# A stage that rests on another engine opens a pair's slot in the table of steps

## The edit

`front_loads` builds the same steps with a helper `stage`, which notes the number of each stage's first step in a set, `fresh`. `place_steps` stops filling a slot where the next step is in that set, unless it is the slot's first. Room that is left is carried over as before, up to one pair's worth. The generators of the engines, and their waits, are the same.

```diff
-        def norm_loads(g):
-            yield from [(0.1, 0.1)] * (g.nb + 7)
-            yield from [(1.5, 2.0)] * (2 * g.nb)
...
-            head = [*norm_loads(g), *[light] * 5, *[(mm, op / 4)] * (4 * CC * ng), *[light] * 5]
-            steps = head + [(mm, tap)] * (2 * CC * ng) + [light] * 5
-            steps += [(2.2, tap / 2 + 0.7)] * (4 * nb) + [(0.1, 0.5)] * 12 + [(0.8, tap + 0.9)] * (2 * nb) + [light] * 5
-            steps += [(mm, tap + op / 3)] * (3 * KC * ng) + [light] * 5 + [(0.2, 0.6)] * 19
-            steps += [(mm, 2 * op / 3)] * (3 * KC * ng) + [light] * 7 + [(2.2, 0.43)] * (8 * nb) + [light] * 3
-            steps += [*norm_loads(g), *[light] * 5, *[(1.4, 0.1)] * (2 * nb), *[light] * 3]
+            steps, fresh = [], set()
+
+            def stage(*loads, chain=5):
+
+                fresh.add(len(steps))
+                steps.extend(loads)
+                steps.extend([light] * chain)
+
+            def norm():
+                stage(*[light] * (nb + 8), chain=0)
+                stage(*[(1.5, 2.0)] * (2 * nb), chain=4)
+
+            norm()
+            stage(*[(mm, op / 4)] * (4 * CC * ng))
+            head = len(steps)
+            stage(*[(mm, tap)] * (2 * CC * ng))
+            stage(*[(2.2, tap / 2 + 0.7)] * (4 * nb), *[(0.1, 0.5)] * 12, chain=0)
+            stage(*[(0.8, tap + 0.9)] * (2 * nb))
+            stage(*[(mm, tap + op / 3)] * (3 * KC * ng))
+            stage(*[(0.2, 0.6)] * (ng + 6), chain=0)
+            stage(*[(0.2, 0.6)] * 4, chain=0)
+            stage(*[(0.2, 0.6)] * (9 - ng), chain=0)
+            stage(*[(mm, 2 * op / 3)] * (3 * KC * ng))
+            stage(light, light, chain=0)
+            stage(*[(2.2, 0.43)] * (8 * nb), chain=3)
+            norm()
+            stage(*[(1.4, 0.1)] * (2 * nb), chain=3)
             per = 2 * ng + 1
             top = 1.7 * g.nf / per
             q = 2 * mm * ng / per
-            steps += [(q, 0.1)] * (3 * per) + [(q, top)] * (per * (NCH - 3)) + [(0.1, top)] * (3 * per) + [light] * 4
+            stage(*[(q, 0.1)] * (3 * per), *[(q, top)] * (per * (NCH - 3)), *[(0.1, top)] * (3 * per), chain=4)
...
-        def place_steps(loads, head, pieces, lo, hi, pace):
+        def place_steps(loads, head, fresh, pieces, lo, hi, pace):
...
-                while at < limit and pe > 0 and dve > 0:
+                while at < limit and pe > 0 and dve > 0 and not (at in fresh and at > first):
                     pe, dve, at = pe - loads[at][0], dve - loads[at][1], at + 1
```

More of the change, by code:

```diff
@@ L415, in front_loads @@
             late = 4
-            return [(pe, dve) for (pe, _), (_, dve) in zip(steps + [light] * late, [light] * late + steps)], len(head)
-        def place_steps(loads, head, pieces, lo, hi, pace):
+            loads = [(pe, dve) for (pe, _), (_, dve) in zip(steps + [light] * late, [light] * late + steps)]
+            return loads, head, fresh
+        def place_steps(loads, head, fresh, pieces, lo, hi, pace):
             pe_room, dve_room = pace - PE_BASE, pace - DVE_BASE
@@ L447, in spread_front @@
                 lo = max(lo, at)
-                loads, head = front_loads(g)
+                loads, head, fresh = front_loads(g)
                 routes = ROUTE_LOADS * len(later_turns(before[g.n]))
@@ L452, in spread_front @@
                     pace += 0.05
-                    found = place_steps(loads, head, routes, lo, hi, pace)
+                    found = place_steps(loads, head, fresh, routes, lo, hi, pace)
                 for i, (count, piece) in found.items():
```

## The program it belongs to

```python
n = rmsnorm(x, g_mix) * (1 + sc1) + sh1
z = n @ w_in                                  # a_lin, a_gate, u, v, g_a, g_b
a = a_lin * jax.nn.sigmoid(a_gate)
a = silu(layernorm(causal_dwconv(full, w_dw, b_dw), g_cn, b_cn)) @ w_conv_out   # width 31
v = layernorm(v, g_v, b_v)
b_br = (u * chunk_spatial_gate(v, w_s, b_s)) @ w_gmlp_out
m = sigmoid(g_a) * a + sigmoid(g_b) * b_br
x = x + gt1 * (m @ w_out)
n2 = rmsnorm(x, g_ffn) * (1 + sc2) + sh2
x = x + gt2 * peer(n2, w_q, k1, k2, u_tab, v_tab)
# peer: q = n2 @ w_q, two top-16 of 128 keys for 8 heads, top-16 of their 256 sums,
#       gelu(u_tab[eid] . n2) * softmax gate, summed over v_tab[eid]: 128 experts a row
y = rmsnorm(x, g_final)
```

## Baseline

| | |
|---|---|
| median of 3 runs | 3209.68 us |
| the profiled execution's own time | 3212.76 us |
| its span | 3210.9 us |
| TensorE matmul busy | 2355.3 us (73%) |
| VectorE busy | 2114.2 us (66%) |
| ScalarE busy | 990.0 us (31%) |
| GpSimd busy | 1193.8 us (37%) |
| DMA | 1239.99 MB, mean 386 GB/s |
| granted clock, mean | 0.803 |

### One profiled run, no edit

One profiled execution on the slowest core, in us unless ns is written; L12 is line 12 of the kernel. 1 busy time (PEld: TensorE's weight loads), 2 busy tenths in 40 slices (PEclk: granted clock), 3 DMA queues, 4 the chain that ended last, 5 costly groups with the idle time before them and its releaser, 6 DMA issues.

```text
span 3210.9 us, 29372 instructions
## 1 busy us (share of the span) xinstructions
PE 2355.3 (73%) x8956; PEld 937.9 (29%) x8956; DVE 2114.2 (66%) x5469; ACT 990.0 (31%) x2527; POOL 1193.8 (37%) x1072
## 2 busy tenths in 40 slices
PE   7998576988989557877788788656565665576665
PEld 5777242544555112332234334200000000010000
DVE  1535978786569987578655568995666556455554
ACT  1112233232332334242232333232333233223422
POOL 2001233433333434445433443554444444344442
PEclk9999797989989667979989989876676667666566
DMA  8545998999999999999999999999999999999997
GB/s 294 205 176 199 394 382 342 417 371 370 418 413 401 377 382 421 420 420 408 420 374 418 420 421 412 416 398 421 421 421 421 421 421 421 418 413 422 422 423 314
DMA packets 198190, 1239.99 MB, mean 386 GB/s; under 512 B 27952, under 2 KB 27952, under 8 KB 65936
## 3 DMA queue, kind: packets, MB, share of 16 engines
q0 software_dynamic: 149728, 1084.20, 82.1%
q1 hardware_dynamic: 48304, 153.91, 12.6%
HBM read 1229.01 MB, written 9.02 MB: 386 GB/s over the span
## 4 chain that ended last, share of the span: by engine, by line
DMA 41%; PE 30%; DVE 20%; issue 4%; ACT 3%; POOL 2%; SPq 0%; ACTq 0%; DVEq 0%; POOLq 0%
DMA big<-in_experts,eid 18%; PE ps L632 15%; DMA more_rows<-in_experts,eid 10%; DMA w<-in_experts,eid 9%; PE ps L970 7%; DVE big L1986 5%; DVE arena L1502 2%; PE ps L787 2%; DVE more_rows L1986 2%; POOL big L1342 1%; DMA arena<-in_experts,eid 1%; DVE eid_s L1743 1%; PE ps L688 1%; DVE big L1444 1%; DVE eid L1750 1%
## 5 line engine op out<-in xcount | busy, mean ns | idle before, releaser
L1342 POOL DMA_INDIRECT big<-in_experts,eid x710 | 805.9, 1135 | 1448.2 <-PE ps L970 1066.0
L1986 DVE SCALAR_TENSOR_TENSOR big<-big,xr 128x1024 f32<-128x1024 f32 x710 | 858.4, 1224 | 519.8 <-DMA big<-in_experts,eid 504.0
L970 PE MATMUL ps<-big,wd 128*32 128x512 f32 x2840 | 794.5, 788 | 444.0 <-ACT wd L1273 432.4
L1271 ACT ACTIVATE wd<-mask,act 128x32 f32<-128x32 f32 x1024 | 327.9, 320 | 1681.6 <-DVE big L1986 1102.7
L632 PE MATMUL ps<-big,wring 128*128 128x384 f32 (+2 forms) x1584 | 547.6, 497 | 15.6 <-DVE arena L1591 7.5
L1342 POOL DMA_INDIRECT more_rows<-in_experts,eid x236 | 275.3, 1167 | 390.6 <-PE ps L970 349.5
L1986 DVE SCALAR_TENSOR_TENSOR more_rows<-more_rows,xr 128x1024 f32<-128x1024 f32 x236 | 286.0, 1225 | 192.9 <-DMA more_rows<-in_experts,eid 186.6
L970 PEld LDWEIGHTS ps<-big,wd 128*32 128x32 f32 x2840 | 100.6, 121 | 1044.9 <-ACT wd L1273 966.5
L970 PE MATMUL ps<-more_rows,wd 128*32 128x512 f32 x944 | 266.1, 777 | 171.2 <-ACT wd L1273 169.5
L632 PEld LDWEIGHTS ps<-big,wring 128*128 128x128 f32 x1584 | 301.6, 196 | 278.8 <-issue 94.0
L1273 ACT ACTIVATE wd<-wd,gate 128x32 f32<-128x32 f32 x1024 | 329.0, 321 | 33.1
(11 more groups left out here) (301 smaller groups left out, 2123.6 us busy)
## 6 DMA issues: line engine op xcount, KB each, us to landing
wring<-in_w_in SPq DMA_DIRECT2D x67, 512.0 KB, 8.3
wring<-in_w_q SPq DMA_DIRECT2D x64, 512.0 KB, 8.5
big<-in_experts,eid POOLq DMA_INDIRECT x710, 16.1
wring<-in_w_ada SPq DMA_DIRECT2D x18, 512.0 KB, 5.0
big<-in_w_ada SPq DMA_DIRECT2D x16, 512.0 KB, 8.0
wring<-in_w_out SPq DMA_DIRECT2D x16, 512.0 KB, 8.5
xr<-in_w_ada SPq DMA_DIRECT2D x14, 512.0 KB, 4.2
wring<-in_w_v SPq DMA_DIRECT2D x11, 512.0 KB, 7.8
```

Of the source, the lines that this page charges most:

```text
L970: mm = mmul(ps[QUAD * j:QUAD * (j + 1), half, :], wd[:, 2 * (at % 4) + jj, :], values[:, at_h], start=(m == 0), stop=(m == HALF - 1))
L1271: ac(wd[:, c + jj, :], mask[:], ACT.Gelu, scale=act[:, c + jj:c + jj + 1]).then_inc(S["gelu"], 1)
L1342: gp.indirect_dma_start(row(r), None, t["experts"], bass.IndirectOffsetOnAxis(ap=index, axis=0)).then_inc(s_row[r], 16)
L1986: v.scalar_tensor_tensor(out=row(r)[:, 0:D], in0=row(r)[:, 0:D], scalar=1.0, in1=x, op0=ALU.mult, op1=ALU.mult, accum_out=act[:, c:c + 1]) ...
```

## Timing with the edit

Run time stayed within half a per cent, up by 0.16%.

With the rule the kernel takes 3217.27 us (median of 20 runs, 3213.8 to 3224.89), beside 3212.75 us before (median of 20 runs, 3207.94 to 3217.83): a ratio of 1.0016, 95% interval 1.001 to 1.0023. It is slower by 0.16%, about 5 us, and not faster by 9 as predicted.

The account below looks back on a forecast made before the run. Expert transfers bound the kernel, so only their losses beside the front can be won: 10 to 15 us from stage waits, less 3 to 5 us for breaks, about 9 us gained, giving 3200 us, between 3176 and 3220.

Parts of the forecast that it names:

- two terms of the sum: Whole kernel: 10 to 15 us won from stage waits, less 3 to 5 us for the breaks; gain about 9 us.
- What bounds the kernel: Second and third groups' front: close to the expert transfers' limit, 419 GB/s; only what transfers lose beside the front is winnable.
- the prediction counted 15 us: 500 to 600 us: transfers at 355 GB/s against 419 GB/s, 15 us lost, part of the losses being stage starts.
- About 30 us of stage waits: TensorE's front: about 15 us in two measured lines, about as much in smaller ones; half already hidden by row buffers.
- The two waits that the prediction named: TensorE's waits for the v stage, 10.2 us in two, and for the merged branch, 4.9 us in two.
- What a stage that opens a slot waits for was issued at least one slot earlier: Opened slots: VectorE finishes it before this pair's dot products, so the wait overlaps one the value products have anyway.
- The breaks' cost: Front slots: short stages (norm, mean, variance, residual gate) take a slot each, remaining slots become fuller; 3 to 5 us, estimated.
- The prediction's strongest way to slower: Second group: pace rises more than thought, TensorE busy 84.76 of 100 us; two more microseconds lost per 100 us, 3222 us.

## Afterwards

### Why the prediction was wrong

The prediction was 3200 us, 9 us faster; the kernel became 5 us slower, 1.0016 of before (1.001 to 1.0023). The time lies inside the range given, 3176 to 3220 us; the direction is wrong, and so is the size of two terms of the sum: the gain was put too high and its price too low.

**The main cause is the price of the fuller slots in the second group.** The front's steps are dealt out to slots, one beside each pair of gathered tiles, and the pace is the time that the table reckons for a pair, which sets how full a slot may be. With the rule a slot ends early where the next step starts a stage (a break), and that step opens the next slot. The room that a break leaves unused has to be found elsewhere, and the search raised the second group's pace from 7.4 to 7.6. This pace without any break made the kernel slower by 0.23% (0.14 to 0.32), 7 us; a pace of 8.0 without any break by 1.36%, 43 us. With the breaks of 13 of the 17 stages, which leave the pace at 7.4, it was 1.0006 of before (0.9997 to 1.0015), and between 470 and 1120 us the transfers ran at 389 GB/s as before, against 386 with all breaks and 383 with the higher pace alone. The whole rule in the second group alone cost 0.29% (0.19 to 0.40). The loss lies where no stage starts: from pair 102 to 120 every kernel at pace 7.6, with breaks or without, fell back by 8.5 to 9.7 us against the kernel before, and the one with 13 breaks at pace 7.4 by nothing; 1.4 to 7.5 us of it came back by pair 126. What stays open is how the 0.29% divides: the pace alone packs the front tighter than the rule does (its front ends three pairs earlier than before, the rule's one), and the four breaks that were left out together with the pace may cost something of their own.

Point by point:

- *What bounds the kernel: the expert transfers, and only what they lose beside the front can be won.* Right as far as the runs show. The last 980 us stayed at 412 GB/s, and the kernels that became slower had lower GB/s beside a front. But not every loss there is one of stage starts: from 500 to 600 us, where the prediction counted 15 us, TensorE waited for no stage, only 15.0 us for the value products' weights, and with the rule the stretch stayed at 352 GB/s (355 before).
- *About 30 us of stage waits, half of them hidden, so 10 to 15 us to win.* This step failed. The two waits that the prediction named did shrink, from 10.2 to 2.9 us and from 4.9 us to none, but others grew, the output projection's from 2.0 to 8.3 us, the second branch's from 7.5 to 11.1, and one for a piece of weights from 0.3 to 5.3. The sum of TensorE's waits but for those for the value products' weights was 109.8 us before and 108.7 us after. Nor is that sum what the time follows: with an opened slot's steps all behind the value products it fell to 50.4 us, and the kernel took 2.1% longer than before.
- *What a stage that opens a slot waits for was issued at least one slot earlier.* Not for the short stage of the residual gate. ScalarE runs two steps behind TensorE, so its copy of the gate falls into the slot that the output projection opens, and there behind that pair's dot products. TensorE waited for it 2.15 us in the second group, ran 8.86 us of matmuls, and only then the value products. This step failed too, but it isn't shown to be the cause: with the two breaks around it taken out, the time was 1.0012 of before (1.0003 to 1.0021), which can't be told from that of the whole rule.
- *The breaks' cost: 3 to 5 us, from fuller slots.* Of the right kind, but this term of the sum failed too: it was too small. The higher pace alone cost 7 us. The prediction's strongest way to slower, that the pace must go up in the second group and TensorE can't take it, is half of what happened, with 3217 us in place of the 3222 that it gave. The pace did go up, but where the kernel with the rule falls back, from pair 102 on, VectorE is the full engine: between 1000 and 1100 us it is busy for over 91 of 100 us and TensorE for 71, and there the transfers fell from 402 to 388 GB/s.
- *The rule can help.* It does in places, by the traces. In the second group 600 to 700 us went from 381 to 402 GB/s, and at pair 78 the kernel was 6.8 us ahead (2.0 and 2.8 in two others with the same table up to there). In the third group the wait ahead of the value products near the mean fell from 7.99 to 2.54 us, 1600 to 1700 us went from 383 to 395 GB/s, and between pairs 210 and 216 the kernel won 6.3 us, some of which it then lost again. The rule in both groups costs 0.16%, in the second group alone 0.29%, so the third group's share would be a gain of about 4 us; the intervals meet, and the rule in the third group alone wasn't run. There the front has 184 pairs in place of 98, the pace rose by 0.05 only, and the transfers were already at 410 GB/s before:

```profile
1120.00:2140.00 1020.00, 771.05 (x2968) 310.77 (x2968) 737.40 (x1872) 339.06 (x882) 440.27 (x366) 0.86 1.00 410
```

Why fuller slots cost though the front's work is the same is argued, from one run: a pair with an empty slot can't be faster than its transfer (2.1 MB, 5.0 us at 420 GB/s), so what a too full slot loses is only partly given back by an emptier one. With the second group's pace at 8.0 and no break the loss stood at 57 us at pair 108, where the front was nearly done; the empty slots up to pair 126 ran at 5.0 us a pair and gave back 20 us.

The full rate itself is that of the transfers: in every kernel here the best stretches, such as 1300 to 1400 us and 2300 to 2700 us, stand at 419 to 422 GB/s. The Trainium skill, "DMA: Bandwidth & Descriptors", section "Where 436 GB/s comes from", gives 435.2 GB/s as the ceiling of the fabric and calls 425 GB/s, measured in a transfer of 16 MB, near that rate; this trace agrees with a rate just under that. The same section of the Trainium skill has about 358 GB/s as the limit for transfers between HBM and SBUF; the traces of this program, on one core, stand above it, and the measurement decides.

### What to carry to other kernels

When background work is dealt out to slots beside a stream that is bound by transfers, a rule that forbids some placements is paid in the density of the others; look first at what the search must raise, and try that increase by itself, which here gave the sign and a loss of the right size. Ask of each stretch whether an engine is near full: in the dense group the rule lost 8 to 9 us, in the sparse one it won some 4 by the difference of two ratios. And the sum of an engine's waits is a poor guide: it stayed the same in a slower kernel and halved in the slowest.

### What was unexpected of the hardware

Nothing in the engines themselves. The size of the order's effect was: the same instructions, with TensorE's steps of 34 opened slots behind the value products and not half ahead of them, took 1.9% longer (1.0210 of before in place of 1.0016), with DMA at 364 in place of 386 GB/s between 470 and 1120 us.
